# A hybrid decoder layer on eight cores: cross output projection in high and low parts, convolution spread over the gated stage, joined queries

### What does this kernel compute?

```python
def reference(...):                      # one layer; the same for the sample tokens with caches
    yp = ffn_half_step(yp, ffn1_norm, ffn1_gate, ffn1_up, ffn1_down)
    q, k, v, u = project_in(rmsnorm(yp, mix_norm), w_in)       # u = a * sigmoid(g)
    o_a = merge_by_denominator([dilated_branch_prompt(q, k, v, slopes, wdw, dil)
                                for (wdw, dil) in ((128, 1), (512, 4), (2048, 16))])
    o_b = conv_branch(u_ext, conv_w, conv_b, conv_ln_g, conv_ln_b)   # 31 taps, LayerNorm, silu
    yp = yp + concatenate([o_a, o_b]) @ w_out
    mk, mv = mem_kv(mem_prompt, mem_norm, w_ck, w_cv)
    yp = yp + cross_attend(rmsnorm(yp, xattn_norm), mk, mv, w_cq, w_co)
    yp = ffn_half_step(yp, ffn2_norm, ffn2_gate, ffn2_up, ffn2_down)
    return rmsnorm(yp, final_norm)       # and keys, values, u, mk, mv, the new caches
```

### Which lines change?

- The cross output projection is split into high and low parts like the feed-forward; its eight weight tiles join the split stream, and the first pair of the second feed-forward's tiles has places of its own.
- The high and low halves of the normed tokens stand in one tensor, and a query product of the high weights takes both (2 x 188 columns).
- The gated rows are turned in three tiles of 128 tokens (before, four of 98, the sample rows among them). Turning, placing and the first 39 taps of the convolution are spread between the a/g units; the other taps lie between keys, under the values and one per attention step.
- VectorE scales keys straight from PSUM (before, a ScalarE copy and a GpSimd product) and makes the low parts of the values' weights.
- The last weight tile of the values is worked off token tile by token tile, with the first scores ahead of the last. There are five bias buffers (before, three), and scores are cut 300 + 300 (before, 512 + 88).
- Late query parts, the cross attention's sample work, the convolution's mean, the square root of the norm after the cross output and the last gains stand in other places.

```diff
-UROWS = 98
-UT = TA // UROWS
+UROWS = 128
+UT = (TA - TS) // UROWS
...
+QCOLS = TS + QBLOCKS * QB
...
+         + [("v", j) for j in range(CT)] + [("co", w) for w in range(SLOTS)]
+         + [("gate2", 0), ("up2", 0)] + [("co", w) for w in range(SLOTS, KT)]
+         + [(n, f) for f in range(1, NF) for n in ("gate2", "up2")])
...
-            if n >= 3:
-                sp.wait_ge(S("s_masked"), n - 2)
-            sp.dma_start(pb[:, n % 3], I["prompt_bias"][n]).then_inc(S(f"pb_in{n % 3}"), 16)
+            if n >= PB:
+                sp.wait_ge(S("s_masked"), n - PB + 1)
+            sp.dma_start(bias_place(n), I["prompt_bias"][n]).then_inc(S(f"pb_in{n % PB}"), 16)
...
-                mm = three(ps[:, Q_BANKS[j], 0:QCOLS], hi[:, k], lo[:, k], hh[:, k, 0:QCOLS], hl[:, k, 0:QCOLS],
-                           k == 0, k == KT - 1)
+                both = ps[:, Q_BANKS[j], 0:2 * QCOLS].rearrange("p (a n) -> p a n", a=2)
+                if k == KT - 1:
+                    pe.matmul(both[:, 0], lo[:, k], hh[:, k, 0:QCOLS], start=False, stop=False)
+                mm = pe.matmul(both, hi[:, k], hboth[:, :, k, 0:QCOLS], start=(k == 0), stop=(k == KT - 1))
+                if k < KT - 1:
...
+        def glu_turn(c):
             pe.wait_ge(S("glu"), c + 1)
+            if c == 0:
+                pe.wait_ge(S("roots_out"), 2)
+            if c >= 2:
+                pe.wait_ge(S("ut_lo"), c - 1)
             for t in range(UT):
-                mm = pe.transpose(ps[0:UROWS, c, t * P:(t + 1) * P], uT[:, c, t * UROWS:(t + 1) * UROWS], ident[:])
+                mm = pe.transpose(ps[0:UROWS, c % 2, t * P:(t + 1) * P], uT[:, c, TS + t * UROWS:TS + (t + 1) * UROWS],
+                                  ident[:])
             mm.then_inc(S("ut_done"), 1)
-        turned_roots(rs_all, VROWS, VT, 6)
-        keys(0)
-        pe.wait_ge(S("perm_in"), 16)
-        pe.wait_ge(S("ut_lo"), CT)
-        for c in range(CT):
+        def glu_places(c):
+            if c == 0:
+                pe.wait_ge(S("perm_in"), 16)
+            pe.wait_ge(S("ut_lo"), c + 1)
             chans = slice(c * P, (c + 1) * P)
             for half in range(2):
-                i = 2 * c + half
                 cols = slice(half * (UW // 2), (half + 1) * (UW // 2))
-                if i >= 4:
-                    pe.wait_ge(S(f"perm_out{half}"), c - 1)
+                if c:
+                    pe.wait_ge(S(f"perm_out{half}"), c)
                 for t in range(UT):
-                    pe.matmul(ps[:, i % 4, 0:UW // 2], utokh[:, t, chans], perm[:, t, cols], start=(t == 0), stop=False)
-                    mm = pe.matmul(ps[:, i % 4, 0:UW // 2], utokl[:, t, chans], perm[:, t, cols], start=False,
+                    pe.matmul(ps[:, 2 + half, 0:UW // 2], utokh[:, t, chans], perm[:, t, cols], start=(t == 0),
+                              stop=False)
+                    mm = pe.matmul(ps[:, 2 + half, 0:UW // 2], utokl[:, t, chans], perm[:, t, cols], start=False,
                                    stop=(t == UT - 1))
                 mm.then_inc(S("perm_done"), 1)
...
+        gated(0, 0)
+        gated(0, 1)
+        pe.wait_ge(*NI.after("rstd", NC))
+        turned_roots(rs_all, VROWS, VT, 0)
         for j in range(1, CT):
-            keys(j)
+            gated(j, 0)
+            glu_turn(j - 1)
+            gated(j, 1)
+            glu_places(j - 1)
+        keys(0, 0)
+        glu_turn(CT - 1)
+        keys(0, 1)
+        glu_places(CT - 1)
+        for j in range(1, CT):
+            for c in range(NC):
+                keys(j, c)
...
+        hi, lo = unit("v", CT - 1)
+        for t in range(VT):
+            if t == VT - 1:
+                pe.wait_ge(S("v_out"), 1)
+                pe.wait_ge(S("v_out_last"), 1)
+                scores(0)
+            for kk in range(2):
+                mm = value_products(hi, lo, CT - 1, kk, t)
+            mm.then_inc(S("v_done"), 1)
...
-        pe.wait_ge(S("xo_out"), HX)
-        pe.wait_ge(S("xco_out"), 2)
+        pe.wait_ge(S("co_lo"), HX + 1)
         for w in range(KT):
-            project("co", w, co, 4)
+            if w >= 4:
+                pe.wait_ge(S("co_out"), w - 3)
+            split_tile("co", w, ps[:, w % 4, 0:2 * T2], co[:, 0:3:2].rearrange("p a k n -> p k a n")
+                       ).then_inc(S("co_done"), 1)
...
+        for w in range(SLOTS - 1):
+            hi_part(OWN_UNITS + w)
...
+                hi_part(OWN_UNITS + SLOTS - 1)
+            if n == 6:
+                for u in FIRST_FFN:
+                    hi_part(u)
...
+        for k in range(Y_SCALAR, KT):
+            act.activation(yT[:, k], x[:, k, 0:T2], ACT.Copy, scale=vecs[:, G_FIN + k:G_FIN + k + 1]
+                           ).then_inc(S("y_gain_late"), 1)
...
+            q = ps[:, Q_BANKS[j], 0:QCOLS]
+            operand(dve.tensor_copy(hf[:, j, 0:QCOLS], ps[:, Q_BANKS[j], QCOLS:2 * QCOLS]))
+            add_half(q, hf[:, j, 0:QCOLS])
...
+        dve.wait_ge(S("conv_in"), 32)
         for j in range(CT):
-            queries(j)
-        norm_inverse(NI, 1)
-        for j in range(CT):
+            if j:
+                glu_rows_lo(j - 1)
+                if j >= 2:
+                    conv_taps(TAPS_GATED[2 * j - 3][1])
...
+        def scaled_key(i):
+            j, c = divmod(i, NC)
+            c0, cn = CHUNKS[c]
+            dve.wait_ge(S("k_done"), i + 1)
+            dve.tensor_tensor(kT[:, j, c0:c0 + cn], ps[:, 4 + i % 4, 0:cn], rs[:, c], ALU.mult
+                              ).then_inc(S("k_scaled"), 1)
+        glu_rows_lo(CT - 1)
+        conv_taps(TAPS_GATED[2 * CT - 3][1])
+        conv_columns(CT - 1)
+        dve.wait_ge(lo_done, SPLIT_AT["v", 0])
+        for j in range(CT):
+            scaled_key(NC * j)
+            conv_taps(TAPS_KEYS[0])
+            scaled_key(NC * j + 1)
+            conv_taps(TAPS_KEYS[1])
+            lo_part(SPLIT_AT["v", j])
+            conv_taps(TAPS_KEYS[2])
+        conv_taps(NCONV - (NSTEP - 1) - tapped_so_far[0])
...
         mask(0)
-        for n in range(NSTEP):
-            if n + 1 < NSTEP:
-                mask(n + 1)
-            normalise(n)
-            if n < NSTEP - 1:
-                conv_taps(at_step, at_step + TAPS_STEP[n])
-                at_step += TAPS_STEP[n]
-        at_sample = at_step
+        normalise(0)
+        for n in range(1, NSTEP):
+            mask(n)
+            conv_taps(1)
+            if n > 1:
+                normalise(n - 1)
+        normalise(NSTEP - 1)
...
+                if name == "co" and 0 < w <= SLOTS:
+                    dve.wait_ge(lo_done, OWN_RING[w - 1])
+                    lo_part(OWN_RING[w - 1])
                 dve.wait_ge(S(f"{name}_done"), w + 1)
+                if name == "co":
+                    operand(dve.tensor_tensor(x[:, w, 0:T2], ps[:, bank(w), T2:2 * T2], x[:, w, 0:T2], ALU.add))
...
+        for k in range(Y_SCALAR):
+            dve.tensor_scalar(yT[:, k], x[:, k, 0:T2], vecs[:, G_FIN + k:G_FIN + k + 1], None, ALU.mult
+                              ).then_inc(S("y_done"), 1)
         own_inverse("fin")
-        for k in range(KT):
-            dve.scalar_tensor_tensor(out=yT[:, k], in0=x[:, k, 0:T2], scalar=vecs[:, G_FIN + k:G_FIN + k + 1],
-                                     in1=rs2[:], op0=ALU.mult, op1=ALU.mult).then_inc(S("y_done"), 1)
+        dve.wait_ge(S("y_done"), Y_SCALAR)
+        for i in range(2):
+            half = slice(i * KT // 2, (i + 1) * KT // 2)
+            if i:
+                dve.wait_ge(S("y_gain_late"), KT - Y_SCALAR)
+            dve.tensor_tensor(yT[:, half], yT[:, half], rs2[:].unsqueeze(1).to_broadcast([P, KT // 2, T2]), ALU.mult
+                              ).then_inc(S("y_done"), 1)

```

More of the change, by code:

```diff
@@ L176 @@
 PLAIN = 2
+Y_SCALAR = 5
 Q_BANKS = (2, 3, 6, 7)
@@ L200 @@
 FIRST_GATED = SPLIT.index(("a", 0))
+V_MADE = CT - 1 + VT
+VALUES = [SPLIT.index(("v", j)) for j in range(CT)]
 HALF_SUMS = [("gate", f) for f in range(4)]
-WHOLE = [(n, w) for n in ("out", "cq", "co") for w in range(KT)]
+WHOLE = [(n, w) for n in ("out", "cq") for w in range(KT)]
 LOADS = []
@@ L217 @@
 SPLIT_AT = {u: i for i, u in enumerate(SPLIT)}
-OWN_UNITS = SPLIT_AT["gate2", 0]
+OWN_UNITS = SPLIT_AT["co", 0]
+FIRST_FFN = [SPLIT_AT["gate2", 0], SPLIT_AT["up2", 0]]
+OWN_RING = [u for u in range(OWN_UNITS + SLOTS, NSPLIT) if u not in FIRST_FFN]
 def decoder_layer(nc, I, O):
@@ L424, in decoder_layer, with conv_order, bias_place, by_chunk @@
     NX = len(xsteps)
[L425 to L428, removed]
+    NCONV = CT * CONVW
+    TAPS_GATED = ((1, 7), (1, 3), (2, 8), (2, 4), (3, 8), (3, 9))
+    def conv_order():
+        ops, made, last = [], [0] * CT, None
+        for tiles, n in TAPS_GATED + ((CT, NCONV - sum(n for _, n in TAPS_GATED)),):
+            for _ in range(n):
+                left = [c for c in range(tiles) if made[c] < CONVW]
+                c = min([c for c in left if c != last] or left, key=lambda c: made[c])
+                ops.append((c, made[c]))
```

(95 more changed lines are left out.)

434 lines of the change are left out of this document (242 added, 192 removed).

### What does the profiler show before the change?

One profiled execution on the slowest core, in us unless ns is written; L12 is line 12 of the kernel. 1 busy time (PEld: TensorE's weight loads), 2 busy tenths in 40 slices (PEclk: granted clock), 3 DMA queues, 4 the chain that ended last, 5 costly groups with the idle time before them and its releaser, 6 DMA issues.

```text
span 888.3 us, 15079 instructions; the slowest of 8 cores (884.9 to 888.3 us)
## 1 busy us (share of the span) xinstructions
PE 856.4 (96%) x5906; PEld 826.1 (93%) x5906; DVE 531.9 (60%) x937; ACT 385.4 (43%) x705; POOL 455.9 (51%) x263
## 2 busy tenths in 40 slices
PE   3999999999999999999999999998999999999996
PEld 3979999999999999999999999976799799999996
DVE  4899774747647466384659433697933256444545
ACT  4756425344353443534438331206542355444442
POOL 0606537676686766867667651650000007766771
PEclk9999999999999999999999999999999999999999
DMA  8766203141332313413143562357868344666550
GB/s 235 234 195 190 91 28 101 60 126 48 95 105 63 119 49 96 118 55 114 49 142 108 175 193 90 99 162 210 259 193 283 109 174 155 234 236 231 213 213 35
DMA packets 36513, 126.30 MB, mean 142 GB/s; under 512 B 5089, under 2 KB 7649, under 8 KB 35329
## 3 DMA queue, kind: packets, MB, share of 16 engines
q1 hardware_dynamic: 35076, 118.65, 42.3%
q10 hardware_dynamic: 1239, 5.42, 1.9%
q0 software_dynamic: 128, 1.28, 0.5%
HBM read 119.16 MB, written 6.17 MB: 141 GB/s over the span
## 4 chain that ended last, share of the span: by engine, by line
PE 85%; DVE 8%; issue 3%; DMA 2%; ACT 2%; DVEq 0%; SPq 0%; ACTq 0%
PE ps L618 18%; PE ps L620 18%; PE ps L619 18%; PE ps L947 7%; PE ps L1123 6%; PE ps L975 5%; PE ps L950 3%; PE ps L987 2%; DVE x L1624 2%; DMA pb<-in_prompt_bias 1%; DVE wl L1572 1%; PE ps L871 1%; DMA memT<-in_memT 1%; DVE hl L1550 1%; PE ps L1053 1%
## 5 line engine op out<-in xcount | busy, mean ns | idle before, releaser
L1993 POOL TENSOR_TENSOR wl<-raw,wh 128x1024 fp32r<-128x1024 f32 (+1 forms) x122 | 276.7, 2282 | 299.2 <-ACT wh L1153 292.2
L1153 ACT CAST wh<-raw 128x1024 fp32r<-128x1024 f32 (+1 forms) x146 | 144.5, 996 | 71.8 <-PE ps L620 49.0
L618 PE MATMUL ps<-hh,wh 128*128 128x300 f32 (+2 forms) x504 | 154.0, 306 | 1.2 <-issue 0.6
L620 PE MATMUL ps<-hl,wh 128*128 128x300 f32 (+2 forms) x504 | 153.9, 305 | 0.0
L619 PE MATMUL ps<-hh,wl 128*128 128x300 f32 (+2 forms) x504 | 153.8, 305 | 0.0
L1993 POOL TENSOR_TENSOR wl<-wsum,wh 128x1024 fp32r<-128x1024 f32 x36 | 88.7, 2474 | 70.8 <-ACT wh L1153 70.8
L618 PE MATMUL ps<-hidh,wh 128*128 128x300 f32 x352 | 106.6, 303 | 0.9 <-DVE x L1624 0.3
L620 PE MATMUL ps<-hidl,wh 128*128 128x300 f32 x352 | 105.6, 300 | 0.0
L619 PE MATMUL ps<-hidh,wl 128*128 128x300 f32 x352 | 105.3, 299 | 0.0
L947 PE MATMUL ps<-h,wh 128*128 128x368 f32 x352 | 103.3, 362 | 0.0
L618 PEld LDWEIGHTS ps<-hh,wh 128*128 128x128 f32 x504 | 95.2, 189 | 1.9 <-issue 1.0
(11 more groups left out here) (245 smaller groups left out, 1739.9 us busy)
## 6 DMA issues: line engine op xcount, KB each, us to landing
raw<-in_split SPq DMA_DIRECT2D x146, 512.0 KB, 5.0
whole<-in_whole SPq DMA_DIRECT2D x24, 512.0 KB, 9.6
wd<-in_direct SPq DMA_DIRECT2D x22, 512.0 KB, 5.1
pb<-in_prompt_bias SPq DMA_DIRECT2D x12, 281.2 KB, 6.9
Kc<-in_cache_k SPq DMA_DIRECT2D x4, 640.0 KB, 6.9
Vc<-in_cache_v SPq DMA_DIRECT2D x5, 512.0 KB, 7.8
x<-in_xT SPq DMA_DIRECT2D x4, 600.0 KB, 10.9
perm<-in_conv_places POOLq DMA_DIRECT2D x1, 1249.5 KB, 11.8
```

Source lines behind the costliest of these rows:

```text
L618: pe.matmul(out, w_hi, a_hi, start=first, stop=False, skip_group_check=more)
L620: return pe.matmul(out, w_hi, a_lo, start=False, stop=last, skip_group_check=more)
L1153: act.copy(wh[:, u % SLOTS, ks], src).then_inc(hi_done, 1)
L1993: pool.tensor_tensor(wl[:, u % SLOTS, ks], src, wh[:, u % SLOTS, ks].bitcast(F32), ALU.subtract).then_inc(lo_done, 1)
```

### How fast was the old version?

| | us |
|---|---|
| timed runs: median (lowest to highest) | 934.58 (933.4 to 934.93) |
| span of the profiled execution, slowest core | 888.3 |
| spans of the eight cores | 884.9 to 888.3 |
| TensorE matmul busy | 856.4 (96%) |
| TensorE weight load busy | 826.1 (93%) |
| VectorE busy | 531.9 (60%) |
| ScalarE busy | 385.4 (43%) |
| GpSimd busy | 455.9 (51%) |

### What did the forecast say?

TensorE was taken to bound the kernel; about 8 us of shorter work plus waits of about 2, 1.5 to 2 and 3 us were summed to 14 us off 934.6 us, giving 920.5 us, range 915 to 928.

### Faster or slower?

Faster: a run takes 6.5% less time than it did.

| | before | after |
|---|---|---|
| timed, median, us | 934.27 (933.4 to 934.93, 4 runs) | 874.4 (873.1 to 952.82, 4 runs) |
| ratio after to before | | 0.9353, 95% interval 0.9331 to 0.9375 |
| span of the profiled execution, slowest core, us | 888.3 | 873.5 |
| spans of its eight cores, us | 884.9 to 888.3 | 869.0 to 873.5 |
| TensorE / VectorE / ScalarE / GpSimd busy, us | 856.4 / 531.9 / 385.4 / 455.9 | 846.2 / 540.0 / 390.8 / 449.0 |

The ratio leaves out the execution of 952.82 us, in which the four cores of one die had a mean granted clock of 0.85 to 0.88.

The account below looks back on a forecast made before the run.

Parts of the forecast that it names:

- the 1 to 4 us that VectorE and ScalarE were to cost: Gated stage, cross attention and final root: added VectorE work, ScalarE casts and scalings were allowed to give 1 to 4 us back.
- Shorter queries: Query products: joined queries become split pairs of 0.28 us, so 32 steps fall from 11.5 to about 9.1 us.
- Shorter places and turns: Gated rows: 48 placing products in place of 64 save 3.0 us, four fewer turns 0.5 us.
- the turns off a bare wait: Gated-row turns moved off a bare TensorE wait: 0.5 to 1 us by estimate, within 3 us for several moves.
- The feared VectorE load: Gated and key stages: VectorE falls behind, 1.5 us or more in each of 12 turns, about 940 us; chance slower 0.08.
- Scores ahead of the last value tile: End of the values: one of three scores run alone after a 0.94 us wait goes earlier, about 2 us.
- Bias buffers and taps: Middle of attention: five bias buffers and fewer taps shorten a turn's 0.95 us wait, 1.5 to 2 us over all steps.
- Cross output: Cross output projection: 64 full-precision products of 20.21 us in all become split pairs taking 17.9 us.
- Filled waits before the cross output: Waits ahead of the cross output projection filled with work: 0.5 to 1 us by estimate, within 3 us for several moves.
- the cheaper end: End of the kernel: a cheaper last scaling, 0.5 to 1 us by estimate, within 3 us for several moves.
- the early parts: Query stage: late-query parts made earlier, 0.5 to 1 us by estimate, within 3 us for several moves.

### Why was the prediction wrong?

The prediction took the timed 934.6 us as the kernel's own time, subtracted 14 us and gave 920.5 us (915 to 928). The base was wrong. The direction was right. The size of what the change does inside the kernel, 16.5 us, is near the 14, but partly by luck: 3.2 us of it came from a place for which the sum had no term, and the stages from the gated rows to the values gave 1.2 us where about 4.5 were counted.

**The main cause of the measured 60 us.** Two parts add up. The smaller is the change's own work and waits: on cores that kept their clock, the median span went from 887.1 us (the kernel before, run again on a second chip) to 870.6 us (the kernel after), 16.5 us. The larger, the other 43 us, is the clock. TensorE's granted clock falls to 0.81 for 160 us at a time on some cores, and the slowest core sets the time. One such fall made the kernel before 22.9 us longer (a median span of 910.0 against 887.1 us). Cores at a mean clock of 0.931 to 0.935, which by estimate is two such falls, were 43.8 us longer (930.9 us). Run again on a third chip, it lost the clock on every core of all 11 executions, with its slowest pair at 0.932 in the median one, and took 934.02 us, within 0.3 us of the first chip's median; on a fourth chip it took 932.92 us, with 2 of 56 core spans at a kept clock. The first chip's runs of before have no clocks recorded, so that they were of this kind is inferred from that match and not shown; the runs of after there have them, and three of four kept the clock throughout.

**The failed step.** The step that failed is the base of the sum: the prediction took the timed 934.6 us as the kernel's own time, in which only shorter TensorE work and shorter waits could move the end, and put the clock at nothing. Its sum starts from 934.6 us though the profiled span was 888.3 us, all cores within 3.4 us of each other at a clock of 0.997 to 0.999. Later executions show a timed value 1.8 to 1.9 us above the slowest span (875.35 against 873.5 us). A gap of 46 us says that the timed runs and the profiled one were not alike. What the runs showed in its place: with the clock held the kernel before takes about 890 us (889.8 to 891.2 us in the four executions where every core kept it), and the other 44 us are what clock falls add, which the kernel after had in one of its four runs. The sum applied to a held clock would have been 888.3 + 1.9 - 14 = 876.2 us, against 874.4 measured. Two smaller slips stand beside it: the terms add up to 14.5 to 15 us and not 14, and the 1 to 4 us that VectorE and ScalarE were to cost were named but not taken off the forecast.

**Whether the change takes falls away.** Beside each other on the third chip, before kept its clock on 0 of 88 core spans and after on 36 of 64, though every execution of after had at least one fallen pair there (896.95 against 934.02 us, a ratio of 0.960). On the fourth chip before kept it on 2 of 56 and after with a second tap a step on 28 of 32; on the second, before on 66 of 88 and after with three bias buffers on 32 of 32. On a fifth chip, where both lost it many times in short stretches, the ratio was 0.980, and on the first, 0.935. So the kernel after loses the clock for long less often; which part of the change does it stays open. Three candidates are excluded as the whole cause, and a fourth alone is not enough. With the cross output in full precision, 46 of 88 core spans still kept it. With three bias buffers, or two taps a step, it was kept as stated above. Queries and places alone, put into the kernel before, left it lost on 32 of 40 core spans; but with them the timed median was 911.31 against 932.92 us, so they may carry a part. Holding back the burst of loads at the cross output could not be judged.

What the traces locate has one thing in common: every one of the 160 us falls began within the run of full-precision projections. On four cores of before and six with queries and places alone that was at 707 to 709 us, inside the cross output; on two cores of after at 650.6 to 651 us, in the last microseconds of the output projection; on four with the full-precision cross output at 654 to 657 us, in the cross queries' projection right behind it. On the fifth chip the longest stretches began in these projections too. The weight loads are a rival that shares the place: as core 0 fell with queries and places alone, its DMA engines were busy at a share of 1.03 (706 to 708 us). But core 1 beside it fell in the same microsecond at a share of 0.00, and in the profiled execution of before on the first chip core 4 kept its clock at shares of 0.81 to 0.98 (706 to 712 us). So a core's own loads alone do not do it. Either is a coincidence in place, not a shown cause.

The Trainium skill, page "TensorE: Matmul & The Clock Gate", section "Part 1: The HAM clock gate", has a third state beside 1.2 and 2.4 GHz: a peak-current limiter that, once a third core of a die runs dense matmuls, takes the whole die to 13/16 of the clock and holds it while the load lasts. The level agrees with the 0.81 of the trace. The extent does not: in the traced execution of before, cores 2 and 3 of one die and 4 and 5 of the other fell, their neighbours kept 0.997 and more, and the clock came back after 160 us with the feed-forward still running. By that rule all four cores of a die would have fallen together and stayed there to the end of the feed-forward; the spans decide, and they moved by pairs of cores.

**The terms, point by point.** Medians over the eight cores of the two profiled executions.

- *Shorter queries, 2.4 us.* Right in size, 2.6 us in the full change (13.3 to 10.7 us), but not for the reason given alone. Joined queries in the kernel before made the stage longer on six of eight cores, 13.7 us against 13.3: TensorE waited 1.7 us for the low part of a late query tile, and the clock fell for a while behind it. On the two cores without that fall 12.2 us were left, a gain of 1.1. The gain needs those parts made earlier, which the prediction counted apart.
- *Shorter places and turns, 3.5 us, and the turns off a bare wait, about 1 us.* With queries and places put into the kernel before, the stretch from the norm sums to the first scores fell by 3.1 us. In the full change, from the norm sums to the first attention turn, 3.0 us came. Of them 1.8 belong to the scores moved ahead: before, 4.8 us lay between the end of the values and the first turn; after, 2.0 us, and one score of 1.0 us had been done earlier. That leaves 1.2 us of some 4.5. The feared VectorE load is real, 92.8 us of 106 against 55.8, with three new waits of 2.2 us in sum on the core shown, but nothing like 1.5 us a turn. What took the rest is not shown.
- *Scores ahead of the last value tile, 2 us.* Right, 1.8 us.
- *Bias buffers and taps, 1.5 to 2 us.* Too low: the twelve turns went from 32.0 to 29.2 us. With three buffers put back they took 31.3 us, so the buffers carry 2.1; two taps a step in place of one cost 0.9 us, at the second turn.
- *Cross output, 2.3 us.* Right to within 0.4 us: 19.9 to 18.0 us between first products in the profiled executions, and 2.3 us with full precision put back alone.
- *Filled waits before the cross output and the cheaper end, 3 us together with the early parts.* From the twelfth turn to the end 5.0 us came, 1.9 to 2.3 of them the cross output. On the core shown, 1.3 us lie between the last turn and the output projection, 1.0 between it and the cross output, 0.7 in the second feed-forward, for which the prediction has no term, and only 0.2 at the end, where three gains on ScalarE stand ahead of the final root.
- *Not seen at all, 3.2 us.* The first product of the first feed-forward starts at 63.6 us, before at 66.8. The low parts of its first weight tiles now stand ahead of the low parts of the normed tokens on VectorE, and the waits of 0.60 and 0.74 us for low parts ahead of two of the memory values' tiles are gone. ScalarE also makes the high parts of these tiles earlier. The gain is put down to this order of weight parts, which the change alters in a few lines outside the diff shown; it is read from the two traces, and no run put the order back.

### What carries over to other kernels?

Before a sum is taken from a measured time, hold that time against the profiled span and the clocks of all cores: if they differ by more than what is usual (1.8 us here), the timed runs hold something that the profile does not, and it may be larger than the change (43 against 16.5 us here). Judge an edit by the cores that kept their clock, and report the time with its clocks. Shorter matmuls pay only where their operands come in time: joined queries put into the kernel before brought nothing on six of eight cores, and 1.1 us on the other two; with the weights' low parts made earlier the stage gained 2.6 us.

### What did the runs show of the hardware?

- TensorE's granted clock has a level of 0.81 beside 1.0 and 0.5 (2.4 and 1.2 GHz). On three chips every long fall in a trace lasted about 160 us; on the fifth chip it came in many pieces, most of them 4 to 20 us long, the longest 43 us. Neighbouring cores (0 and 1, 2 and 3, and so on) fell together with nearly equal mean clocks, and a pair could fall while the other pair of its die did not.
- The kernel before, unchanged, took medians of 934.3, 911.9, 934.0, 932.9 and 948.3 us on five chips, with 887 us spans on cores that kept their clock wherever there were any.
- With the joined queries put into the kernel before, TensorE waited 1.71 to 1.73 us for one operand on all eight cores. On six of them the granted clock then dropped towards its lower level of 1.2 GHz (a mean of 0.61 over 4 us on core 0) with back-to-back work in it, and the stage took 13.7 us; on the two without the drop it took 12.2. So what followed the wait cost 13.7 - 12.2 = 1.5 us more, about as much as the wait itself.
